# RWKV-7 decoder step: head norm split into the first 128 tokens and the rest, first loads in halves

## Chip, cores and metric

One core of one Trainium2 chip runs the whole step as one program. The metric is the device time in microseconds. The profile is of one more execution, with its own time.

## The reference

Two layers over 256 prompt tokens and 8 sample tokens (264 rows), model width 1024, all in float32. Layer 0 mixes with RWKV-7 (12 heads of 64), layer 1 with gated linear attention; beside each runs a 4-head attention over 256 memory tokens. After each mixer come the output projection and a mixture of 32 experts. The part that matters here is the end of the RWKV-7 mixer:

```python
S_fin, y = lax.scan(step, S0, ...)                       # recurrence over tokens, per head
mean = jnp.mean(y, -1, keepdims=True)                    # over the 64 columns of a head
var = jnp.mean(jnp.square(y - mean), -1, keepdims=True)
gn = ((y - mean) * lax.rsqrt(var + RWKV_GN_EPS)) * ln_g + ln_b
bonus = jnp.sum(r4 * k4 * r_k, -1, keepdims=True) * v4
out = (gn + bonus) * g
x = x + concat([out, mem_attention(...)]) @ w_out        # then norm, routing, experts
```

## The kernel before

Layout: activations stand transposed, 128 columns of the width on the partitions and 264 tokens along the free dimension, so the 768 mixer columns are six pairs of heads (`PAIRS`). Every engine has its program written out by hand; semaphores order them.

**Start.** SyncE's queue loads the memory tokens, two small gain vectors, the memory weights, x and the rest. TensorE transposes the memory tokens (`memory_T`), ScalarE scales and copies them (`mm_T`), and `memory0` multiplies them with the memory weights, once all eight copies are there.

**Recurrence.** The 256 prompt tokens go in four chunks of 64 (`NCH`). A chunk is a set of named rounds (N, NT, ..., U3, RHS, W1, S0, H1, H2, H3, Z, Y), each 24 or more small products of TensorE followed by a copy of ScalarE or an operation of VectorE out of two PSUM banks. `weave` writes the rounds of two chunks into each other; the list ORDER is what TensorE, ScalarE and VectorE each follow in order. Its 96 rounds use four pairs of banks in turn (`n % 4`). The last rounds, all of the last chunk, are U3, RHS, W1, Bn, S0, Kn, H1, PT, H2, QT, H3, Z, Y. Meanwhile GpSimd and VectorE step the state of the sample tokens (`pieces`, `sample_sum`); VectorE's last `sample_sum` stands between H2 and QT, GpSimd's last pieces end some 10 us earlier.

**Head norm.** After the last Y, for all 264 tokens: TensorE sums the heads' columns (`head_sums(vL, 3)`, six products with a block of ones), then makes the state output (24 products, `qn_ps` 4). VectorE subtracts the mean (L2050) and squares (L2052), TensorE sums the squares (`head_sums(TT[1], 4)`), ScalarE takes logarithm and exponential (L1623 to L1625), VectorE applies gates, inverse root and bias in two halves (L2053 to L2061: `half_mixed`, then T_MIXED, which is `t_dve` at 9).

**Output and experts.** `first_steps` multiplies the first 128 tokens with the attention part (the last two of eight steps) and, after `half_mixed`, with the first three; `output` does the rest, then the 8 sample tokens, then the other 128, with norm, router and routing in between. The experts' weights stream through SyncE's queue, in its order: after `qn_ps` 4 the norm's gain, the router's weights and the store of the sample state (L472); when that store has landed, the down weights of expert 1 (L478); after T_MIXED the weights of experts 0 and 2 and, as output tiles end, of expert 1; then `refill(3, 0, 0)`, whose first half waits for four of eight steps of expert 0's up product (L501).

Of the kernel before, what the change touches and what calls it, by code (L numbers as in the profile page):

```python
# [97 lines left out]
ORDER = weave()  # L98

# [35 lines left out]
mm_in mm_ss mm_rs memg_in memg_ps memg mm_T_ps mm_T mm_T1 kv_stored kv1_stored  # L135
# [3 lines left out]
half_rs half_mixed dec_in dec_mul dec_sum dec_half dec_vec x_out act_chain dve_chain pool_chain""".split()  # L139


def build(nc, A, O, dbg=None):
    with ExitStack() as ctx:
# [208 lines left out]

        block = ctx.enter_context(nc.Block())
# [28 lines left out]
        def _(sp):  # L382
# [12 lines left out]
            def load_memory(l):  # L395

                sp.dma_start(att[l][0], A["mem_prompt"][0].rearrange("(m p) d -> p m d", p=128)).then_inc(s["mm_in"], 16)
# [6 lines left out]
            def load_w_mem(l):  # L404

                load_chunk(lambda b: [k3(b, KT)], [A["w_mem_kv"][l].rearrange("(k p) n -> p k n", p=128)])
# [138 lines left out]
        def _(pool):  # L545
# [54 lines left out]
            def mixer0():  # L600
# [53 lines left out]

                pool.wait_ge(s["t_act"], T_STATE_OUT + 1)
# [72 lines left out]
        def _(pe):  # L728
# [49 lines left out]
            def memory_T():  # L778

                mem = att[0][0]  # L780
                pe.wait_ge(s["mm_in"], 16)
                for k in range(KT):
                    for m in range(2):
# [22 lines left out]
            def memory0():  # L806

                memT = att[0][2]
                pe.wait_ge(s["mm_T"], KT)
                w = k3(chunk_in(), KT)  # L810
                for m in range(2):
                    product(lambda k: memT[:, k, 128 * m:128 * (m + 1)], 128, lambda k: w[:, k, :], n=2 * MEMW)
# [186 lines left out]

            def mixer0():  # L1000
# [62 lines left out]
                def group(c, name, *terms):  # L1063

                    n = ORDER.index((c, name))
                    for o in NEEDS.get(name, ()):
                        pe.wait_ge(s["c_" + ROUNDS[o]], c_at(c, o, 1))
                    if n >= 4:
                        was = ORDER[n - 4]
                        pe.wait_ge(s["c_" + ROUNDS[was[1]]], c_at(*was, 1))  # L1070
                    last = [None, None]
                    for two in zip(HEADS[0::2], HEADS[1::2]):
                        for i, term in enumerate(terms):
                            for hf, q, u in two:
                                lt, rh = heads(term, u, 3 * hf + q)
                                last[hf] = pe.matmul(ps[2 * (n % 4) + hf][64 * u:64 * u + 64, C * q:C * (q + 1)], lt, rh,  # L1076
                                                     start=(i == 0), stop=(i == len(terms) - 1))
                    for hf in range(2):
                        last[hf].then_inc(s["c_ps"], 1)
# [4 lines left out]
                for c, name in ORDER:  # L1084
# [4 lines left out]
                    if (c, name) == (0, "NT"):  # L1089
                        pe.wait_ge(s["t_dve"], T_SCALED)  # L1090
                    if (c, name) == (NCH - 1, "Y"):
                        sample_out()
# [21 lines left out]
                head_sums(vL, 3)  # L1114
# [183 lines left out]
            for l in range(DEPTH):  # L1298
# [4 lines left out]
                (lambda: output(0, steps=range(3, KT - 2)), finish1)[l]()  # L1303
# [136 lines left out]
        def _(act):  # L1440
# [46 lines left out]
            def attention(l):  # L1487

                mem, gmem, memT, kvn, kT, qT, qs, smx, snx, ssm, srs, sc_s, sp_s, spT = att[l]
                if l == 0:  # L1490
# [4 lines left out]
                    act.wait_ge(s["mm_in"], 16)  # L1495
                    for m in range(2):
                        act.activation(h[:, m, :], mem[:, m, :], ACT.Square, scale=D ** -0.5, accum_out=mm_st[:, m:m + 1]).then_inc(s["mm_ss"], 1)
# [60 lines left out]
            def mixer0():  # L1558
# [43 lines left out]
                for c, name in ORDER:  # L1602
# [3 lines left out]
                    if (c, name) == (NCH - 1, "Y"):  # L1606
                        act.wait_ge(s["qn_ps"], 3)
# [4 lines left out]
                    for hf in range(2):  # L1612
                        act.wait_ge(s["c_ps"], c_ps_at(c, name, hf))
                        b = ps[2 * (ORDER.index((c, name)) % 4) + hf][:, 0:3 * C].rearrange("p (q n) -> p q n", q=3)
                        act.copy(to[:, 3 * hf:3 * hf + 3, :], b).then_inc(s["c_act"], 1)
# [5 lines left out]
                act.wait_ge(s["sum_ps"], 4)  # L1621
                for q in range(PAIRS):
                    link(act.activation(TT[1][:, q, :], ps[2 + q][:, 0:T], ACT.Ln, scale=1.0 / 64, bias=cst[:, 2:3]))  # L1623
                act.activation(TT[1][:, 0:3, :], TT[1][:, 0:3, :], ACT.Exp, scale=-0.5).then_inc(s["half_rs"], 1)
                act.activation(TT[1][:, 3:PAIRS, :], TT[1][:, 3:PAIRS, :], ACT.Exp, scale=-0.5).then_inc(s["t_act"], 1)  # L1625
# [120 lines left out]
        def _(dve):  # L1746
# [201 lines left out]
            vec = lambda at: vecT[:, at:at + PAIRS].unsqueeze(2).broadcast_to([128, PAIRS, T])  # L1948
            V_KK, V_KA, V_RK, V_LG, V_LB = 60, 66, 72, 78, 84

            def mixer0():
# [67 lines left out]
                for c, name in ORDER:  # L2019
# [3 lines left out]
                    for hf in range(2):  # L2023
                        dve.wait_ge(s["c_ps"], c_ps_at(c, name, hf))
                        b = ps[2 * (ORDER.index((c, name)) % 4) + hf][:, 0:3 * C].rearrange("p (q n) -> p q n", q=3)
# [19 lines left out]
                    if (c, name) in between:  # L2045
                        sample_sum(between[c, name])

                dve.wait_ge(s["sum_ps"], 3)
                for q in range(PAIRS):
                    link(dve.scalar_tensor_tensor(out=T0[:, q, :], in0=ps[2 + q][:, 0:T], scalar=-1.0 / 64, in1=vL[:, q, :], op0=ALU.mult, op1=ALU.add))  # L2050
                mark(dve.memset(sq[:, 0:1], 0.0), "t_dve", 7)
                mark(dve.tensor_tensor(T1, T0, T0, ALU.mult), "t_dve", 8)  # L2052
                link(dve.tensor_tensor(vld, vld, vec(V_LB), ALU.add))  # L2053
                dve.tensor_tensor(vld, vld, vg, ALU.mult)
                link(dve.tensor_tensor(vg, vg, vec(V_LG), ALU.mult))
                link(dve.tensor_tensor(T0, T0, vg, ALU.mult))
                for n, done in enumerate((("half_rs", 1), ("t_act", 7))):
                    half = slice(3 * n, 3 * n + 3)
                    dve.wait_ge(s[done[0]], done[1])
                    link(dve.tensor_tensor(T0[:, half], T0[:, half], T1[:, half], ALU.mult))  # L2060
                    last = dve.tensor_tensor(mixedT[:, half, :], T0[:, half], vld[:, half], ALU.add)  # L2061
                    if n == 0:
                        mark(last, "half_mixed", 1)
                mark(last, "t_dve", 9)
# [266 lines left out]
```

## Time and profile before

| | |
|---|---|
| time, median of 3 runs | 1434.06 us (1431.86 to 1434.8) |
| the profiled execution, its time | 1430.63 us |
| its span, first to last instruction | 1429.0 us |
| mean granted TensorE clock | 0.884 |
| busy: PE, DVE, ACT, POOL | 1092.0, 475.9, 253.1, 117.8 us |
| DMA over the span | 463.53 MB, 324 GB/s |

PE is TensorE's matmul row and PEld its weight loads, DVE is VectorE, ACT ScalarE, POOL GpSimd, SP SyncE; SPq is SP's queue, which issues DMAs. L12 is line 12 of the kernel. A float32 matmul shows as two instructions. Times are microseconds from the span's start, unless marked ns.

### The profile page before, as it was taken

How to read it: one execution, taken by the hardware profiler on the slowest of the kernel's cores; microseconds unless marked ns; L12 is line 12 of the kernel's file. 1: busy time of each engine (PE TensorE's matmuls, PEld its weight loads, DVE VectorE, ACT ScalarE, POOL GpSimd, SP SyncE). 2: the span in 40 equal slices, each digit the busy share in tenths (PEclk: the TensorE clock that was granted, in tenths of full speed). 3: DMA queues.
4: the chain of work that ended last, by engine and by line, in shares of the span. 5: the costliest groups of instructions: out<-in, count | busy, mean ns of one | idle time of the engine just before them, and what ended most of it. 6: DMA issues, size and time to landing. Idle time of an engine off the chain costs nothing.

```text
span 1429.0 us, 29665 instructions
## 1 busy us (share of the span) xinstructions
PE 1092.0 (76%) x12801; PEld 641.5 (45%) x12801; DVE 475.9 (33%) x1238; ACT 253.1 (18%) x667; POOL 117.8 (8%) x172
## 2 busy tenths in 40 slices
PE   6999998789666676666667899998666767667574
PEld 4577898455323233233334566655232333333242
DVE  3635565553212212112122443434212212122123
ACT  3223332211101101010112241111111010111112
POOL 3000396100000000000001010100000000000000
PEclk9999999898988878888887898999878888788788
DMA  9532500698999999999999155379999999999994
GB/s 334 164 103 71 122 4 4 212 422 346 427 427 432 427 429 428 427 432 427 428 427 337 45 155 170 117 321 422 428 425 429 429 427 431 427 428 430 426 428 207
DMA packets 70221, 463.53 MB, mean 324 GB/s; under 512 B 12050, under 2 KB 32796, under 8 KB 45116
## 3 DMA queue, kind: packets, MB, share of 16 engines
q1 hardware_dynamic: 68492, 456.01, 78.3%
q0 software_dynamic: 1648, 6.33, 1.6%
q8 instruction: 64, 1.05, 0.3%
q14 instruction: 17, 0.14, 0.0%
HBM read 455.73 MB, written 6.59 MB: 324 GB/s over the span
## 4 chain that ended last, share of the span: by engine, by line
PE 47%; DMA 44%; DVE 5%; issue 2%; ACT 1%; SPq 1%; POOLq 0%; DVEq 0%; POOL 0%; ACTq 0%
DMA slot<-in_exp_w_up 42%; PE bank L775 11%; PE bank L1282 6%; PE bank L1274 5%; PE bank L1076 5%; PE bank L1289 4%; PE bank L1139 3%; DMA slot<-in_exp_w_down 2%; PE bank L980 2%; PE bank L971 1%; PE bank L745 1%; PE bank L825 1%; PE bank L997 1%; PE bank L945 1%; SPq L376 1%
## 5 line engine op out<-in xcount | busy, mean ns | idle before, releaser
L1282 PE MATMUL bank<-slot,arena 128*32 128x256 f32 x3968 | 305.8, 434 | 217.9 <-DMA slot<-in_exp_w_up 217.2
L1282 PEld LDWEIGHTS bank<-slot,arena 128*32 128x32 f32 x3968 | 131.3, 123 | 369.0 <-issue 177.4
L1476 ACT COPY arena<-bank 32x256 f32<-32x256 f32 x252 | 91.6, 364 | 633.4 <-PE bank L1289 631.2
L1274 PE MATMUL bank<-h,arena 128*32 128x256 f32 x1536 | 140.7, 518 | 20.1 <-DVE arena L1833 20.1
L1837 DVE STREAM_TRANSPOSE arena<-bank 128x256 f32<-128x256 f32 x64 | 28.9, 451 | 337.2 <-PE bank L1274 337.2
L1289 PE MATMUL bank<-slot,arena 128*32 128x256 f32 x1984 | 121.4, 386 | 5.8 <-DMA slot<-in_exp_w_down 5.8
L1274 PEld LDWEIGHTS bank<-h,arena 128*32 128x32 f32 x1536 | 66.9, 150 | 87.4 <-issue 49.9
L1337 PE MATMUL bank<-arena 128*128 128x512 f32 x128 | 70.9, 640 | 32.8 <-ACT arena L1476 22.7
L590 POOL TENSOR_SCALAR arena<-arena 128x1 f32<-128x1 f32 (+2 forms) x18 | 4.6, 255 | 1027.5 <-ACT h L1453 988.5
L1289 PEld LDWEIGHTS bank<-slot,arena 128*32 128x32 f32 x1984 | 65.6, 113 | 52.2 <-issue 11.1
L2234 DVE TENSOR_TENSOR x<-bank,x 128x512 f32<-128x512 f32 x64 | 44.1, 691 | 125.2 <-PE bank L1337 124.9
L775 PE MATMUL bank<-slot 128*128 128x264 f32 x288 | 67.4, 390 | 0.7
L1842 DVE SCALAR_TENSOR_TENSOR arena<-arena,bank 128x128 f32<-128x128 f32 x64 | 18.5, 289 | 139.0 <-ACT arena L1467 138.5
L775 PEld LDWEIGHTS bank<-slot 128*128 128x128 f32 x288 | 53.8, 190 | 13.8 <-issue 2.0
L1337 PEld LDWEIGHTS bank<-arena 128*128 128x128 f32 x128 | 19.4, 188 | 63.6 <-DVE x L2234 29.2
L775 PE MATMUL bank<-hT,slot 128*96 128x264 f32 (+1 forms) x192 | 45.8, 399 | 1.4 <-ACT hT L1463 1.4
L1139 PE MATMUL bank<-slot,hT 128*128 128x384 f32 x128 | 43.1, 490 | 0.0
L1467 ACT ACTIVATE arena<-bank 128x128 f32<-128x128 f32 x64 | 17.8, 278 | 136.2 <-PE bank L1282 136.2
L775 PEld LDWEIGHTS bank<-hT,slot 128*96 128x96 f32 (+1 forms) x192 | 33.8, 179 | 12.2 <-ACT hT L1463 2.0
L1076 PE MATMUL bank<-slot 64*64 64x64 f32 x864 | 36.4, 226 | 3.2 <-DVE slot L2027 3.2
L1076 PEld LDWEIGHTS bank<-slot 64*64 64x64 f32 x864 | 32.6, 142 | 3.6 <-DVE slot L2027 3.6
L1139 PEld LDWEIGHTS bank<-slot,hT 128*128 128x128 f32 x128 | 23.8, 190 | 16.1 <-ACT slot L1484 0.8
(399 smaller groups left out, 1249.4 us busy)
## 6 DMA issues: line engine op xcount, KB each, us to landing
slot<-in_exp_w_up SPq DMA_DIRECT2D x124, 2048.0 KB, 21.4
slot<-in_exp_w_down SPq DMA_DIRECT2D x62, 2048.0 KB, 17.0
slot<-in_w_in SPq DMA_DIRECT2D x6, 1536.0 KB, 7.2
slot<-in_w_out SPq DMA_DIRECT2D x4, 2048.0 KB, 7.9
arena<-in_exp_w_up SPq DMA_DIRECT2D x4, 2048.0 KB, 25.9
slot<-in_w_in SPq DMA_DIRECT2D x3, 2048.0 KB, 10.4
slot<-in_w_in SPq DMA_DIRECT2D x5, 1024.0 KB, 7.9
slot<-in_w_mem_kv SPq DMA_DIRECT2D x2, 2048.0 KB, 13.9
```

Of the source, the lines that this page charges most:

```text
L775: last = pe.matmul(p[0:m, 0:n], w(k), rhs(k), start=(k == 0), stop=(k == kt - 1))
L980: last = pe.matmul(p[:, :], mixedT[:, k, c:c + m], buf[n][:, k, :], start=(k == 0), stop=(k == KT - 1))
L1076: last[hf] = pe.matmul(ps[2 * (n % 4) + hf][64 * u:64 * u + 64, C * q:C * (q + 1)], lt, rh, start=(i == 0), stop=(i == len(terms) - 1))
L1139: last = pe.matmul(p[:, 0:384], hT[:, k, 128 * t:128 * (t + 1)], buf[:, k, :], start=(k == 0), stop=(k == KT - 1))
L1274: last = pe.matmul(ps[0][strip * CAP:(strip + 1) * CAP, 0:DW], G[:, t, :], h[:, t, strip * DW:(strip + 1) * DW], start=(t == 0), stop=(t = ...
L1282: last = pe.matmul(ps[bank][strip * CAP:(strip + 1) * CAP, 0:2 * FW], xs[par][:, k, :], up_cols(wup[slot_j], k, strip), start=(k == 0), st ...
L1289: last = pe.matmul(ps[bank][strip * CAP:(strip + 1) * CAP, 0:DW], actT[:, f, :], down_unit(slot_j, f)[:, strip * DW:(strip + 1) * DW], sta ...
L1337: last = pe.matmul(ps[bank][:, :], S4T[:, c:c + 128], Y4[:, 512 * (n % 2):512 * (n % 2 + 1)], start=True, stop=True)
L1476: last = act.copy(Y4[CAP * j:CAP * (j + 1), DW * u:DW * (u + 1)], ps[6 + j % 2][CAP * u:CAP * (u + 1), 0:DW])
L1837: dve.transpose(xs[par], ps[0][:, 0:DW].rearrange("p (j k) -> p k j", k=KT)).then_inc(s_done, 1)
L1842: dve.scalar_tensor_tensor(out=ex, in0=ex, scalar=1.0, in1=gate, op0=ALU.add, op1=ALU.mult).then_inc(q[0], 1)
L2234: last = dve.tensor_tensor(x[:, t, cols], ps[bank][:, :], x[:, t, cols], ALU.add)
```

## The change

Head norm: the first 128 tokens (EARLY) are taken out of the norm after the last Y. Their head sums come before round Bn of the last chunk, their mean and squares on VectorE after its U3, the sums of squares before round PT, logarithm and exponential on ScalarE before its last Y copy. The last ten rounds use three pairs of banks instead of four, so that the fourth holds these sums. The gate products for all tokens (vld, vg) and the early tokens' own go from VectorE to GpSimd, after its last pieces. After the last round VectorE finishes the early tokens (`half_mixed`), then norms the other 136 (LATE). `first_steps` only does the attention part; tile 0's other six steps run in `output`, and T_MIXED is waited for after them.

First loads: the memory tokens come as two DMAs of 512 columns each, with a semaphore each; the memory weights of layer 0 as two DMAs of four of the eight row blocks; `memory0` starts with the first half and waits for each copy by itself.

```diff
 ORDER = weave()
+LAST_FOUR = (NCH - 1, "Bn")
+PAIR = [n % 4 for n in range(ORDER.index(LAST_FOUR))]
+PAIR += [(1, 0, 2)[n % 3] for n in range(len(ORDER) - len(PAIR))]
+def pair_user(n):
+    return max((k for k in range(n) if PAIR[k] == PAIR[n]), default=None)
...
+        EARLY, LATE = slice(0, 128), slice(128, T)
+        THREE = [slice(0, 3), slice(3, PAIRS)]
+        yc, yss = vkk, vb
+        early_ps = lambda hf: ps[6 + hf][:, 0:3 * N_EARLY].rearrange("p (q n) -> p q n", q=3)
+        late_ps = lambda b, hf: ps[b + hf][:, 0:3 * N_LATE].rearrange("p (q n) -> p q n", q=3)
...
# SyncE: load_memory, load_w_mem
+                for u, sem in enumerate(("mm_in", "mm_in_b")):
+                    cols = slice(u * D // 2, (u + 1) * D // 2)
+                    sp.dma_start(att[l][0][:, :, cols], ...[:, :, cols]).then_inc(s[sem], 16)
...
+                if l == 0:
+                    half = KT // 2
+                    sp.dma_start(k3(wch[BANK[0]], KT)[:, 0:half, :], w[:, 0:half, :]).then_inc(s["w_mem_a"], 16)
+                    load_chunk(lambda b: [k3(b, KT)[:, half:KT, :]], [w[:, half:KT, :]])
...
# GpSimd, mixer0, after its last pieces
+                pool.wait_ge(s["t_dve"], T_SCALED)
+                pool.wait_ge(s["pj_out"], 45)
+                link(pool.tensor_tensor(vld, vld, vec(V_LB), ALU.add))
+                link(pool.tensor_tensor(vld, vld, vg, ALU.mult))
+                pool.tensor_tensor(vg, vg, vec(V_LG), ALU.mult).then_inc(s["gated"], 1)
+                pool.wait_ge(s["gated"], 1)
+                pool.wait_ge(s["t_dve"], 7)
+                pool.tensor_tensor(yc[:, :, EARLY], yc[:, :, EARLY], vg[:, :, EARLY], ALU.mult).then_inc(s["e_gate"], 1)
...
# TensorE: memory0
-                pe.wait_ge(s["mm_T"], KT)
-                w = k3(chunk_in(), KT)
+                w = k3(wch[BANK[0]], KT)
+                pe.wait_ge(s["w_mem_a"], 16)
                 for m in range(2):
...
+                    for k in range(KT):
+                        if m == 0:
+                            pe.wait_ge(s["mm_T"], k + 1)
+                            if k == KT // 2:
+                                chunk_in()
...
# TensorE: head sums of a part of the tokens, rounds, tail
+            def early_sums(src):
+                for q in range(PAIRS):
+                    last = pe.matmul(early_ps(q // 3)[:, q % 3, :], block64[:, :], src[:, q, EARLY], start=True, stop=True)
+                last.then_inc(s["sum_ps"], 1)
...
+                    if (c, name) == LAST_FOUR:
...
+                        early_sums(vL)
+                    if (c, name) == (NCH - 1, "PT"):
+                        pe.wait_ge(s["t_dve"], 7)
+                        early_sums(yss)
...
-                head_sums(vL, 3)
+                pe.wait_ge(s["e_ln"], 1)
+                late_sums(vL, 4)
...
                 first_steps(0)
                 pe.wait_ge(s["t_dve"], 8)
-                head_sums(TT[1], 4)
+                late_sums(yss, 6)
                 first_steps(1)
                 pe.wait_ge(s["half_mixed"], 1)
-                first_steps(0, range(3))
-                first_steps(1, range(3))
-                pe.wait_ge(s["t_dve"], T_MIXED)
...
-                (lambda: output(0, steps=range(3, KT - 2)), finish1)[l]()
+                (lambda: output(0, lambda: pe.wait_ge(s["t_dve"], T_MIXED)), finish1)[l]()
...
# ScalarE, before the copies of the last Y
+                        act.wait_ge(s["sum_ps"], 4)
+                        for hf, three in enumerate(THREE):
+                            last = act.activation(yss[:, three, EARLY], early_ps(hf), ACT.Ln, scale=1.0 / 64, bias=cst[:, 2:3])
+                        last.then_inc(s["e_ln"], 1)
+                        act.wait_ge(s["e_ln"], 1)
+                        act.activation(yss[:, :, EARLY], yss[:, :, EARLY], ACT.Exp, scale=-0.5).then_inc(s["e_rs"], 1)
...
# VectorE, in the rounds and after them
+                    if (c, name) == (NCH - 1, "U3"):
+                        dve.wait_ge(s["sum_ps"], 3)
+                        for hf, three in enumerate(THREE):
+                            last = dve.scalar_tensor_tensor(out=yc[:, three, EARLY], in0=early_ps(hf), scalar=-1.0 / 64, in1=vL[:, three, EARLY], op0=ALU.mult, op1=ALU.add)
+                        link(last)
+                        mark(dve.tensor_tensor(yss[:, :, EARLY], yc[:, :, EARLY], yc[:, :, EARLY], ALU.mult), "t_dve", 7)
+                dve.wait_ge(s["e_rs"], 1)
+                dve.wait_ge(s["e_gate"], 1)
+                link(dve.tensor_tensor(yc[:, :, EARLY], yc[:, :, EARLY], yss[:, :, EARLY], ALU.mult))
+                mark(dve.tensor_tensor(mixedT[:, 0:PAIRS, EARLY], yc[:, :, EARLY], vld[:, :, EARLY], ALU.add), "half_mixed", 1)
+                dve.wait_ge(s["sum_ps"], 5)
...
+                mark(dve.tensor_tensor(yss[:, :, LATE], yc[:, :, LATE], yc[:, :, LATE], ALU.mult), "t_dve", 8)
+                link(dve.tensor_tensor(yc[:, :, LATE], yc[:, :, LATE], vg[:, :, LATE], ALU.mult))
+                dve.wait_ge(s["t_act"], 7)
+                link(dve.tensor_tensor(yc[:, :, LATE], yc[:, :, LATE], yss[:, :, LATE], ALU.mult))
+                mark(dve.tensor_tensor(mixedT[:, 0:PAIRS, LATE], yc[:, :, LATE], vld[:, :, LATE], ALU.add), "t_dve", 9)
```

`late_sums` is `early_sums` for the other 136 tokens; ScalarE takes their logarithm and exponential after the state copy, with a one-column logarithm ahead of them.

## Rows read from the trace of the kernel before

**Rows 1.** Windows: stretch, its length, busy time of each engine, clock, DMA share, GB/s.
```profile
279.00:320.00 41.00, 37.62 (x266) 22.43 (x264) 18.85 (x69) 5.19 (x10) 2.22 (x6) 0.92 1.00 422
320.00:331.00 11.00, 10.49 (x110) 5.55 (x114) 6.00 (x31) 0.49 (x4) 0.00 (x0) 0.60 0.43 172
...
345.00:700.00 355.00, 240.10 (x3122) 114.49 (x3114) 77.57 (x217) 43.59 (x126) 0.00 (x0) 0.86 1.01 428
```
**Rows 2.** Timeline of SyncE's queue: start, length, issue.
```profile
266.47 0.89 SPq L472 DMA_DIRECT2D out_sample_rwkv_S<-slot  x2
277.02 0.36 SPq L376 DMA_DIRECT2D slot<-in_exp_w_down  x1
278.40 0.93 SPq L371 DMA_DIRECT2D slot<-in_exp_w_up  x2
...
330.07 2.05 SPq L371 DMA_DIRECT2D slot<-in_exp_w_up  x2
```
**Rows 3.** Waits of SyncE's queue, 255 to 335 us: total, times, longest.
```profile
SPq L376 <- DMA out_sample_rwkv_S<-slot: 9.6, 1, 9.6
```
**Rows 4.** The chain of waits, 225 to 400 us: start, length, what.
```profile
258.23 2.92 PE bank L997 x12
...
276.40 7.66 PE bank L945 x12
284.05 5.15 PE bank L971 x12
...
300.70 1.71 PE bank L961 x16
```
**Rows 5.** Timeline of TensorE's matmuls at the start.
```profile
7.14 3.67 PE L784 MATMUL bank<-ident,arena 128*128 128x128 f32 x16
```
**Rows 6.** The chain of waits, 0 to 80 us.
```profile
1.93 4.86 DMA arena<-in_norm_ffn_g
...
9.64 3.04 ACT arena L1494 x8
...
12.76 13.99 PE bank L775 x32
```
**Rows 7.** What reads or writes the weights' area, 0 to 33 us.
```profile
L392 SPq DMA_DIRECT2D slot<-in_w_mem_kv x2: 424/2550/4677, 2.4 to 8.4; - x2
...
DMA to landing us min/median/max: 10.2/14.6/17.7
```
**Rows 8.** Timeline of TensorE, last rounds and tail.
```profile
241.29 0.87 PE L1076 MATMUL bank<-mixedT,arena 64*64 64x64 f32 x24
...
245.30 0.92 PE L1076 MATMUL bank<-slot 64*64 64x64 f32 x24 [0.20 <-DVE slot L2027]
...
262.62 1.98 PE L945 MATMUL bank<-slot,mixedT 128*128 128x512 f32 x4 [0.64 <-ACT arena L1618]
```
**Rows 9.** Timeline of VectorE, last rounds and tail.
```profile
244.50 0.75 DVE L2027 TENSOR_TENSOR slot<-bank,hT 128x192 f32<-128x192 f32 x2 [4.29 <-PE bank L1076]
...
246.32 0.75 DVE L2027 TENSOR_TENSOR hT<-bank,hT 128x192 f32<-128x192 f32 x2 [0.29 <-PE bank L1076]
...
269.59 1.80 DVE L2055 TENSOR_TENSOR slot<-slot,vecT 128x1584 f32<-128x1584 f32 x1
```
**Rows 10.** Groups by line and form, 258 to 276 us: busy, mean ns of one.
```profile
L2050 DVE SCALAR_TENSOR_TENSOR slot<-bank,slot 128x264 f32<-128x264 f32 x6 | 2.6, 432 | 6.1 <-PE bank L997 6.0
```
**Rows 11.** Timeline of GpSimd.
```profile
231.69 4.96 POOL L626 TENSOR_TENSOR slot<-slot,arena 112x512 f32<-112x512 f32 x4
...
269.66 2.26 POOL L701 TENSOR_TENSOR arena<-arena,mem_g 128x288 f32<-128x288 f32 x1 [4.43 <-DMA arena<-in_router_be]
```
**Rows 12.** Two lines by themselves: ns min/median/max, first and last start.
```profile
L701 POOL TENSOR_TENSOR arena<-arena,mem_g x2: 664/1463/2262, 269.7 to 927.9; 128x288 f32<-128x288 f32 x2
...
L2043 DVE TENSOR_TENSOR arena<-slot,dm x4: 558/1236/1316, 168.8 to 225.5; 128x384 f32<-128x384 f32 x4
```
**Rows 13.** Windows, with the granted clock before the DMA share.
```profile
250.00:257.00 7.00, 5.99 (x112) 5.99 (x114) 2.21 (x9) 0.39 (x2) 0.00 (x0) 0.52 0.23 62
```

More of the change, by code:

```diff
@@ L808, in memory0 @@
                 memT = att[0][2]
-                pe.wait_ge(s["mm_T"], KT)
-                w = k3(chunk_in(), KT)
+                w = k3(wch[BANK[0]], KT)
+                pe.wait_ge(s["w_mem_a"], 16)
                 for m in range(2):
-                    product(lambda k: memT[:, k, 128 * m:128 * (m + 1)], 128, lambda k: w[:, k, :], n=2 * MEMW)
+                    p = bank()
+                    for k in range(KT):
[3 more added lines that the diff above has]
+                                chunk_in()
+                        last = pe.matmul(p[:, 0:2 * MEMW], memT[:, k, 128 * m:128 * (m + 1)], w[:, k, :], start=(k == 0), stop=(k == KT - 1))
+                    tile_done(last)
                 small_T()
@@ L998, in head_sums, with late_sums @@
                 last.then_inc(s["sum_ps"], 1)
+            def early_sums(src):
+                for q in range(PAIRS):
+                    last = pe.matmul(early_ps(q // 3)[:, q % 3, :], block64[:, :], src[:, q, EARLY], start=True, stop=True)
+                last.then_inc(s["sum_ps"], 1)
+            def late_sums(src, b):
+                for q in range(PAIRS):
+                    last = pe.matmul(late_ps(b, q // 3)[:, q % 3, :], block64[:, :], src[:, q, LATE], start=True, stop=True)
+                last.then_inc(s["sum_ps"], 1)
             def mixer0():
@@ L1067, in group @@
                         pe.wait_ge(s["c_" + ROUNDS[o]], c_at(c, o, 1))
-                    if n >= 4:
-                        was = ORDER[n - 4]
+                    if pair_user(n) is not None:
+                        was = ORDER[pair_user(n)]
                         pe.wait_ge(s["c_" + ROUNDS[was[1]]], c_at(*was, 1))
@@ L1495, in attention @@
                     act.wait_ge(s["mm_in"], 16)
+                    act.wait_ge(s["mm_in_b"], 16)
                     for m in range(2):
@@ L1619, in mixer0 @@
                 last.then_inc(s["t_act"], 1)
[L1621 to L1625, printed above, removed]
+                act.activation(warm[:, 0:1], cst[:, 2:3], ACT.Ln)
+                act.wait_ge(s["sum_ps"], 6)
+                for hf, three in enumerate(THREE):
+                    link(act.activation(yss[:, three, LATE], late_ps(6, hf), ACT.Ln, scale=1.0 / 64, bias=cst[:, 2:3]))
+                act.activation(yss[:, :, LATE], yss[:, :, LATE], ACT.Exp, scale=-0.5).then_inc(s["t_act"], 1)
             def mixer1():
@@ L2046, in mixer0 @@
                         sample_sum(between[c, name])
[L2048 to L2063, printed above, removed]
@@ new lines, in mixer0 @@
+                dve.wait_ge(s["e_rs"], 1)
[3 more added lines that the diff above has]
+                dve.wait_ge(s["sum_ps"], 5)
+                for hf, three in enumerate(THREE):
+                    link(dve.scalar_tensor_tensor(out=yc[:, three, LATE], in0=late_ps(4, hf), scalar=-1.0 / 64, in1=vL[:, three, LATE], op0=ALU.mult, op1=ALU.add))
```

30 lines of the change are left out of this document (19 added, 11 removed).

## Prediction

> **What bounds the kernel now.** I began with the busy time by stretches, to see when the DMA engines are the limit. From 345 to 700 us, the experts of layer 0, their share is 1.01 at 428 GB/s: that stage lasts as long as its bytes take [rows 1]. From 279 to 320 us, while layer 0 still computes its output products and its routing, they are just as full (1.00) with the first experts' weights. In between, from 320 to 331 us, the share is 0.43: 0.57 x 11 = 6.3 us of idle time [rows 1]. So the end of layer 0 hangs on two things only: when the first stream starts, and how much of that hole stays open. Layer 1 follows it, and the change leaves it alone.
>
> Next the DMA queue. The hole ends with the issue at 330.07, the refill of expert 0's slot, which waits for four steps of expert 0's up product, hence for TensorE's whole chain of output, norm and routing. The stream starts at 277.02 and 278.40 [rows 2]; the first of these waited 9.6 us for the sample state's store (issued at 266.47) to land [rows 3]. So T_MIXED does not start the stream by itself: the store does, and its issue comes behind loads that wait for the last state products (qn_ps at 4).
>
> Then the chain of waits through the stretch that is changed. From 258.23, the first head sums, to 284.05 + 5.15 = 289.20, the last product of tile 0, are 31.0 us. In it twelve products of 512 columns take 7.66 us (0.64 each) after an idle TensorE and the next twelve 5.15 us (0.43) [rows 4].
>
> **The first loads.** TensorE ends the memory transposes at 7.14 + 3.67 = 10.8 [rows 5] and starts the memory product at 12.76, after all eight copies of ScalarE, of which the first is done near 10.0 [rows 6]. The memory weights land 10.2 us after their issue at 2.4, at 12.6 [rows 7]. With half of the weights and one copy enough, the product can start at 10.8: 1.9 us earlier at best. Against it stand two more issues in front of the two gain loads, on which TensorE's first instruction waits (1.93 + 4.86) [rows 6], up to 0.5 us. Also the transposes run at 0.23 us each, slower than later ones of the same shape; if the first products still share that slowness, half of the 1.9 is lost. Bounds 0 and -1.9; I take -1.2, since both deductions are likely and neither eats it all. Everything up to the recurrence is one TensorE chain, so it passes on. The Trainium skill (DMA: Bandwidth & Descriptors, Bandwidth) speaks against halving: it wants at least 1 MiB in a DMA for 75% of peak, and the memory halves are 512 KB. By it the gain here could be nil and the time 1.2 us longer; no row shows such halves.
>
> **The last rounds.** Two groups of six head sums, 128 columns wide, enter TensorE's order. Each is 12 instructions. Bounds: 0.107 each, as in the 16 of 36 columns in 1.71 us, and 0.243 each, as in the 12 of 264 columns in 2.92 us [rows 4]; the stream of columns should count, so 0.12, or 1.45 us a group. The first group goes in front of Bn, which started at 241.29 [rows 8], and pushes it, S0, Kn and H1 by 1.45. VectorE was idle for 4.29 us before H1's addition [rows 9]; in that hole it now centres (two instructions of 384 columns, by 0.43 for 264 [rows 10] about 0.56 each) and squares 768 columns, which is ready to begin at 244.1.
>
> There it meets GpSimd, which was free after 231.69 + 4.96 = 236.65 [rows 11] and now has three products of 1584 columns, one after another. Their price: 0.664 us for 288 columns alone [rows 12], and 1.24 for 512 [rows 11], thus 2.3 to 2.4 ns a column; with a part that does not grow with the columns, down to 1.6 for the forms with a broadcast. They end, in turn, at 239.5 to 240.5, 243.0 to 244.4, 245.9 to 248.2. VectorE and GpSimd do not work at once on SBUF operands: VectorE's addition of 384 columns took 0.56 alone and 1.24 to 1.32 beside GpSimd's products [rows 12], and GpSimd's 288 columns, issued at 269.66 beside a VectorE product that began at 269.59 and lasted 1.80, took 2.26 instead of 0.66 [rows 9, 11, 12]: it waited for that product's end. So the square waits for the rest of GpSimd's instruction: 0.3 us if the second one is just ending, 1.8 to 4 behind the third. I take 1.8, by the lower prices, since two of the three have the broadcast form. The Trainium skill (SBUF — State Buffer, SBUF: two separate sides) states this as a rule: the shared port pair is locked for the whole instruction and the loser blocks. The rows agree for waits up to 1.6 us; by their largest VectorE wait alone (0.76) the rounds would grow 2.7 instead of 3.8 and the time be 1.1 us shorter.
>
> The squares are then ready at 246.9, and the second group stands in TensorE's order before PT: it runs to 248.35, PT and H2 follow, H2 0.75 behind PT, starting at 249.1 instead of 245.30 [rows 8]. From H2's addition (246.32 [rows 9]) on, all is 3.8 us later: the sample sum, QT, H3, Z, Y. Without the wait for the port it is 2.65; with the longest 5.7. Three bank pairs in place of four add nothing: each reused pair was emptied at least a round earlier, under the inserted sums. ScalarE's new logarithms and exponentials lie in its hole between the copies of Kn and Y.
>
> **The tail.** Six sums of 136 columns (1.5 us) replace six of 264 (2.92): -1.4 for the state products behind them. So the sample store, and the stream behind it, shift by -1.2 + 3.8 - 1.4 = +1.2 us. TensorE's chain from the first sums on is now 1.5 + 1.5 (state products and their copy, 261.15 to 262.62 [rows 4, 8]) + 1.7 + 1.5 + 1.7 (first steps and second sums) + 24 x 0.43 = 18.2 us instead of 31.0: it no longer waits for logarithm, exponential and gating, and no idle time lets the clock fall. half_mixed needs only the early gate and inverse root, both done near 250, while VectorE is still in the rounds. The other tokens' norm ends near 273, under tile 0's products and before the store lands, so it delays neither. TensorE's chain gains 12.8 - 3.8 + 1.2 = 10.2 us and the first refill is issued at 319.9.
>
> **The sum.** The stream is continuous from 278.2; without the hole's early dips it would run out at about 325.9, six microseconds after the first refill is queued. The hole closes: -6.3. With the shift of the start, -6.3 + 1.2 = -5.1 us. Against the profiled execution's own 1430.63 us that is 1425.5; the median of the runs shown is 3.43 us above that execution, so I give 1434.06 - 5.1 = 1429.0. Of the 10.2 us that TensorE gains, half buys nothing.
>
> **Rivals.**
> *The port costs nothing.* GpSimd's second product ends after 244.1 and VectorE gets in before the third. Rounds +2.65: 1427.8. For it: the two times are within a microsecond of each other. Against: the broadcast forms are cheap in the rows.
> *The port costs more.* GpSimd is slower, VectorE stands until 247.8 with H1's addition queued behind the square, and TensorE idles 3 us before the second sums. Rounds +5.7: 1430.9; and if its clock falls, as it did in the 7 us after the sample sum (granted 0.52, the 1.2 GHz level, from 250 on [rows 13]), some 2.3 more: 1433.2.
> *Slower: the gate comes late.* VectorE waits for e_gate in order, in front of the other tokens' norm. At 2262/288 = 7.85 ns a column [rows 12], GpSimd's 5520 columns take 43 us and the gate comes at 280; tile 0's products then end at 292.5, 2.1 us later than now after the front's gain: 1436.2. It decides from a gate at 278, 7.5 ns a column. Against it: that price was paid beside VectorE's long SBUF products, and in the rounds GpSimd's 512 columns kept to 1.24.
> *The hole stays.* If the refill is held by something that does not move with TensorE's chain, only the later start is left: 1435.3. Against it: the queue's wait there is for the up product.
>
> **How the numbers follow.** Forecast (1427 to 1431 with the front's bounds) 0.47; no port cost 0.20; more port cost 0.18, half of it with the fallen clock; late gate 0.07; hole stays 0.08. Faster by over 0.2% (2.9 us, about what can be told from no change) means under 1431.2: the first two, the cheaper half of the third, and a little: 0.77. Slower, above 1436.9: the worse half of the last two, 0.08. The rest, 0.15, is the same. For 8 in 10 the range takes in the port's bounds with the clock, and both ends of the front: 1425.0 to 1433.5.
>
> **What would show it.** Right: the DMA share between the stream's start and 700 us has no hole; the stream starts about 1 us later than 277.0; tile 0's products end some 10 us earlier at 0.43 each; the square of the first 128 tokens lasts well over a microsecond or starts late; Z begins near 253.6. Wrong: a remaining hole, an e_gate that VectorE waits for, H1's addition late by over 4 us, a granted clock at its lower level in tile 0's products, or a memory product that still starts at 12.7.

## The result, and the profile after

The changed kernel takes 1423.51 us (median of 8 runs, 1419.46 to 1428.86); the kernel before, run beside it, 1432.06 (8 runs). The ratio is 0.9942, 95% interval 0.9924 to 0.9959: 8.3 us shorter, 5.9 to 10.9. Forecast were 1429.0 and, in the sum, -5.1. The profiled execution took 1423.58 us.

Windows of the changed kernel, as in [rows 1]:

```profile
279.00:320.00 41.00, 36.87 (x361) 23.13 (x363) 22.92 (x93) 5.69 (x14) 2.22 (x6) 0.92 0.97 405
320.00:331.00 11.00, 10.32 (x195) 5.98 (x191) 5.62 (x21) 2.02 (x6) 0.00 (x0) 1.00 1.02 422
345.00:700.00 355.00, 236.43 (x2994) 110.81 (x2994) 75.58 (x210) 41.58 (x120) 0.00 (x0) 0.84 1.01 428
```

The hole is gone: 1.02 at 422 GB/s from 320 to 331 us, where 0.43 at 172 stood. SyncE's queue, as in [rows 2]:

```profile
268.87 0.90 SPq L500 DMA_DIRECT2D out_sample_rwkv_S<-slot  x2
279.41 0.36 SPq L396 DMA_DIRECT2D slot<-in_exp_w_down  x1
279.86 0.85 SPq L391 DMA_DIRECT2D slot<-in_exp_w_up  x2
...
318.90 2.05 SPq L391 DMA_DIRECT2D slot<-in_exp_w_up  x2
```

The store goes out 2.4 us later than in [rows 2], the first refill 11.2 earlier. TensorE's tail, where [rows 4] had 31.0 us with two idle stretches:

```profile
261.75 1.63 PE L1054 MATMUL bank<-slot,block 128*128 128x136 f32 x12 [0.67 <-issue]
263.31 0.92 PE L1183 MATMUL bank<-dm,gain 64*64 64x64 f32 x24
264.87 1.98 PE L990 MATMUL bank<-slot,mixedT 128*128 128x512 f32 x4 [0.64 <-ACT arena L1688]
266.69 1.55 PE L1054 MATMUL bank<-arena,block 128*128 128x136 f32 x12
268.08 1.88 PE L990 MATMUL bank<-slot,mixedT 128*128 128x512 f32 x4
269.79 10.46 PE L1016 MATMUL bank<-slot,mixedT 128*128 128x512 f32 x24
```

From 261.75 to 280.25 are 18.5 us (forecast 18.2), the 24 instructions of the products (two to a product) at 0.43 to 0.44 each. In the last rounds VectorE's square (L2120) met GpSimd's third product, which ran from 242.87 for 2.83 us:

```profile
242.85 1.02 DVE L2118 SCALAR_TENSOR_TENSOR arena<-bank,slot 128x384 f32<-128x384 f32 x2 [2.90 <-PE bank L1048]
243.91 2.61 DVE L2120 TENSOR_TENSOR arena<-arena 128x768 f32<-128x768 f32 x1
246.55 0.75 DVE L2095 TENSOR_TENSOR slot<-bank,hT 128x192 f32<-128x192 f32 x2
```

On TensorE the two inserted groups of sums (L1048) and, as the last line, round Z:

```profile
241.13 1.60 PE L1048 MATMUL bank<-slot,block 128*128 128x128 f32 x12
242.67 0.92 PE L1133 MATMUL bank<-mixedT,arena 64*64 64x64 f32 x24
...
246.57 1.60 PE L1048 MATMUL bank<-arena,block 128*128 128x128 f32 x12 [0.75 <-DVE arena L2120]
248.11 0.91 PE L1133 MATMUL bank<-arena 64*64 64x64 f32 x24
...
254.60 2.83 PE L1133 MATMUL bank<-slot 64*64 64x64 f32 x48 [2.97 <-DVE slot L2095]
```

Z in the kernel before, and VectorE's last operation of the norm there:

```profile
251.01 2.82 PE L1076 MATMUL bank<-slot 64*64 64x64 f32 x48 [2.97 <-DVE slot L2027]
```

```profile
277.39 0.98 DVE L2061 TENSOR_TENSOR mixedT<-slot 128x792 f32<-128x792 f32 x1
```

The front seemed to give almost nothing. TensorE's matmuls at the start:

```profile
7.38 3.68 PE L822 MATMUL bank<-ident,arena 128*128 128x128 f32 x16
10.84 14.13 PE L856 MATMUL bank<-slot,arena 128*128 128x512 f32 x32
```

The product begins 1.9 us earlier than in [rows 6], but of that 0.24 us were left at 65 us. And between the last down weights of layer 0 (issued at 740.39; before 744.29) and the end, 3.1 of the 7.0 us between the two spans appeared in work that had not been touched. Those were the two questions for the experiments.

### The profile page after: what moved, and what is told of

Same layout as the page of the kernel before. It is cut to its first block, busy times and chain, and to the rows that moved or that the text cites. A ratio compares the mean times of both kernels' runs of the same rounds, so it can differ in the third digit from the quotient of the medians.

```text
span 1422.0 us, 29723 instructions
## 1 busy us (share of the span) xinstructions
PE 1089.8 (77%) x12825; PEld 641.4 (45%) x12825; DVE 471.0 (33%) x1233; ACT 255.1 (18%) x668; POOL 127.2 (9%) x176
## 3 DMA queue, kind: packets, MB, share of 16 engines
q8 instruction: 64, 1.05, 0.3%
## 4 chain that ended last, share of the span: by engine, by line
PE 47%; DMA 44%; DVE 6%; issue 2%; SPq 1%; ACT 1%; POOL 0%; POOLq 0%; DVEq 0%; ACTq 0%
DMA slot<-in_exp_w_up 42%; PE bank L812 10%; PE bank L1345 7%; PE bank L1337 5%; PE bank L1133 4%; PE bank L1352 4%; PE bank L1202 3%; PE bank L1025 2%; PE bank L1016 1%; DMA slot<-in_exp_w_down 1%; PE bank L856 1%; PE bank L870 1%; SPq L396 1%; PE bank L782 1%; DVE arena L2084 1%
## 5 line engine op out<-in xcount | busy, mean ns | idle before, releaser
L1912 DVE SCALAR_TENSOR_TENSOR arena<-arena,bank 128x128 f32<-128x128 f32 x64 | 18.5, 289 | 140.0 <-ACT arena L1530 139.6
```

The source lines that it names most:

```text
L1912: dve.scalar_tensor_tensor(out=ex, in0=ex, scalar=1.0, in1=gate, op0=ALU.add, op1=ALU.mult).then_inc(q[0], 1)
```

## The experiments

Each ran with the kernel before beside it (medians 1432.25 to 1432.36 us of 20 to 29 runs). The diffs are shortened to the lines that matter. From each trace five landmarks are taken: A, the start of ScalarE's exponential of the decay rows just before the recurrence; B, the issue of the sample state's store; C, expert 0's first up weights; R, the first refill; D, the last down weights of layer 0; and the end of the span.

| run | median us | ratio (95%) | A | B | C | R | D | end |
|---|---|---|---|---|---|---|---|---|
| before | 1432.06 | | 133.97 | 266.47 | 278.40 | 330.07 | 744.29 | 1429.0 |
| e8_before_again | one run, 1435.27 | | 140.27 | 272.27 | 283.90 | 334.81 | 748.93 | 1433.6 |
| e1_front_only | 1430.4 | 0.998 (0.9959 to 1.0) | 133.45 | 264.69 | 276.45 | 329.35 | 743.60 | 1429.1 |
| e4_before_store_early | 1432.76 | 1.0006 (0.9989 to 1.0024) | 135.30 | 255.86 | 279.98 | 331.22 | 745.39 | 1430.2 |
| e9_before_warm | 1431.51 | 1.0005 (0.9985 to 1.0025) | 135.89 | 268.08 | 279.97 | 331.60 | 745.84 | 1430.6 |
| after | 1423.51 | 0.9942 (0.9924 to 0.9959) | 133.73 | 268.87 | 279.86 | 318.90 | 740.39 | 1422.0 |
| e7_after_again | 1423.95 | 0.9953 (0.9934 to 0.9973) | 132.98 | 266.41 | 277.39 | 318.07 | 736.62 | 1420.0 |
| e2_norm_only | 1426.91 | 0.9966 (0.995 to 0.9982) | 135.24 | 270.20 | 281.20 | 320.21 | 741.57 | 1423.5 |
| e10_after_gap | 1425.39 | 0.9966 (0.9946 to 0.9987) | 135.35 | 270.73 | 281.69 | 320.69 | 740.25 | 1424.1 |
| e6_wait_all | 1426.32 | 0.9958 (0.9943 to 0.9974) | 132.97 | 267.88 | 278.89 | 326.07 | 739.89 | 1424.0 |
| e11_port_free | one run, 1425.78 | | 134.24 | 268.91 | 279.92 | 321.13 | 739.38 | 1424.1 |
| e3_after_store_early | 1421.47 | 0.9917 (0.9892 to 0.9941) | 133.06 | 257.50 | 276.50 | 318.11 | 736.27 | 1420.7 |
| e5_up_first | 1423.62 | 0.9938 (0.9915 to 0.996) | 132.75 | 268.09 | 273.02 | 320.45 | 736.02 | 1423.0 |
| e12_early_free | 1421.67 | 0.9926 (0.9902 to 0.995) | 133.51 | 257.47 | 275.98 | 318.22 | 736.28 | 1421.6 |

**The two halves of the change, each alone.** e1 puts the first loads' part into the kernel before, e2 takes it out of the changed one:

```diff
-  sp.dma_start(att[l][0], mem)
+  sp.dma_start(att[l][0][:, :, cols], mem[:, :, cols])   # two, one semaphore each
-  pe.wait_ge(s["mm_T"], KT); w = k3(chunk_in(), KT)
+  pe.wait_ge(s["w_mem_a"], 16)                            # then one copy per step
```

> The kernel before with the halved first loads alone. Theory (lost to the clock): the memory product starts 1.7 to 1.9 us earlier than 12.76, but TensorE then enters the second layer's memory product and the cache scores earlier, meets the lower clock level there for longer, and from 65 us on is at most 0.3 us ahead; the sample state's store is issued within 0.3 us of 266.47 and the time within 1 us of the kernel before (ratio 0.999 to 1.001). Rival (the gain passes on, as the prediction had it): 1.2 to 1.8 us earlier at every later landmark, the store at 264.7 to 265.3, the first refill at 328.3, the time 1.2 to 1.8 us shorter.

> The changed kernel with its first loads whole again, as before. Theory (the norm part does it all): the early norm adds 3.8 us to the rounds, the sample state's store is issued at 269.1 (0.24 later than 268.87), the DMA stream has no hole, and the time is within 1 us of the changed kernel: 7 to 8 us under the kernel before by the times so far, of which 3.9 lie at the last down weights of layer 0. Rival (the halves carry a share): 1.2 to 1.8 us longer than the changed kernel, with the store at 270.1 to 270.7.

By the store e1 sided with the rival (264.69), but not all of that is the front: at A it is only 0.5 us ahead of the first trace of before, 1.3 of the store's 1.8 came between A and B, which the edit leaves alone, and at the refill 0.7 were left (its time, 1.9 us shorter, has an interval from 5.9 shorter to none). In e2 A is 1.5 us and the store 1.33 us later than in the changed kernel, and the time is 3.4 us longer, with intervals that just overlap. So the halves very likely carry a share; the theory that the clock ate it was built on one pair of traces.

**The same kernels once more.**

> The changed kernel once more, for a second trace of it and more times. Theory (what the first pair of traces showed beyond layer 0's 3.9 us is the TensorE clock's level at a few places, which differs from execution to execution): columns at 68 us between 66.9 and 67.6, the store at about 268.9 plus or minus 0.7, the last down weights 460.4 after the up weights, but the rest behind them anywhere from 681.5 to 685. Rival (the rest is a property of the changed kernel): 681.6 to 682 again behind the last down weights.

> The kernel before once more, for a second trace of it. Theory (its first trace was a lucky one in the front): TensorE's copies at 68 us between 67.8 and 69.2, the store at 266.5 to 267.9, the first refill at 330 to 331.3, the last down weights 414.2 after it, 684 to 685.5 behind them. Rival (the first trace is the kernel's own): all landmarks within 0.3 us of it.

Both landed outside what was expected: e8's store came 4.4 us behind the upper bound, e7's 1.8 us ahead of the lower one. The memory product tells why one pair was not enough. The two rows in question, e8:

```profile
6.67 3.67 PE L784 MATMUL bank<-ident,arena 128*128 128x128 f32 x16
13.78 16.61 PE L775 MATMUL bank<-slot,arena 128*128 128x512 f32 x32 [3.43 <-DMA slot<-in_w_mem_kv]
```

and e2, with whole loads as well:

```profile
6.56 3.67 PE L813 MATMUL bank<-ident,arena 128*128 128x128 f32 x16
12.18 15.82 PE L804 MATMUL bank<-slot,arena 128*128 128x512 f32 x32 [1.95 <-ACT arena L1541]
```

The kernel before has 13.97 us in its first trace, 16.61 in e8, and 15.66 in e4; with halved loads it is 13.90 to 15.18 in eight traces. e8's waits were longer too. So the first trace of before was a quick one in exactly the place that the change improves. e7 repeats the changed kernel's time within 0.5 us, but its tail behind D is 683.4 and not 681.6: the rival of e7 falls.

**What the idle stretch in front of the product costs.** e9 fills it in the kernel before, e10 brings it back into the changed one:

```diff
 # e9, memory_T
+  for n in range(10):
+      pe.transpose(ps[7][:, 0:128], mem[:, 0, 0:128], ident[:, :])
 # e10, memory0
+  pe.wait_ge(s["mm_T"], KT)
   pe.wait_ge(s["w_mem_a"], 16)
```

> The kernel before with ten more transposes of the same tile behind the sixteen of the memory, into a bank that nothing reads yet: they fill the 2 to 3.4 us in which TensorE waited for the memory product's operands. Theory (after that idle stretch the product's first instructions run at the lower clock level: 15.7 to 16.6 us in three of four executions with whole loads, 13.9 to 15.2 in six with halved ones, which have no such stretch): the product starts at 12.3 to 13.0 as before, but lasts 13.7 to 14.5 and ends at 26.2 to 27.5 in place of 28.3 on average; the time 1 to 1.5 us under the kernel before. Rival (the product is slow because transfers run beside it): 15.5 us again, end near 28, no shorter time.

> The changed kernel, halved loads and all, with the memory product held until all eight copies of ScalarE are done, as before. Theory (of what the halves gain, half is the earlier start and half is that no idle stretch comes in front of the product): it starts at 12.2 to 13.0, lasts 15 to 16.6 us in most executions and ends near 28; the time is 2 to 3 us over the changed kernel, as with whole loads (1426.9). Rival (only the earlier start counts): 14 us, end at 26.5, 1.2 us over the changed kernel.

e9:

```profile
10.31 2.34 PE L788 MATMUL bank<-ident,arena 128*128 128x128 f32 x10
13.17 13.97 PE L775 MATMUL bank<-slot,arena 128*128 128x512 f32 x32 [0.52 <-DMA slot<-in_w_mem_kv]
```

e10, and then its windows of TensorE alone (busy time, instructions, granted clock, DMA share, GB/s):

```profile
12.43 15.70 PE L857 MATMUL bank<-slot,arena 128*128 128x512 f32 x32 [2.23 <-ACT arena L1558]
```

```profile
12.00:14.00 2.00, 1.57 (x3) 0.79 1.03 411
14.00:16.00 2.00, 2.00 (x3) 0.50 1.06 316
16.00:18.00 2.00, 2.00 (x5) 0.86 1.09 353
18.00:20.00 2.00, 2.00 (x6) 1.00 1.08 373
```

The two runs agree with the theory: without the idle stretch 13.97 us under the same transfers (the DMA engines busy 1.05 to 1.09 of 14 to 18 us in both runs), with it 15.70 at a granted clock of 0.50, the 1.2 GHz level, and three instructions in two microseconds in place of six. One trace of each proves little, since the kernel before once had 13.97 with the stretch in place.

All fourteen traces together say more. In each of them the first record of the granted clock is one of the full level. With halved loads and no stretch it begins at 9.7 to 13.1 us (eight traces), in e9 at 12.8. With the stretch it begins at 11.3 (the first trace of before), 15.8 (e4), 15.9 (e2) and 19.1 (e8); in e10 it begins at 9.7, and the clock falls to 0.50 from 13.1 to 16.6. Ahead of that record a window reads 1.00 for want of any, as in e8, where the product's pace up to 18 us is half of the later one:

```profile
14.00:16.00 2.00, 2.00 (x3) 1.00 1.06 360
16.00:18.00 2.00, 2.00 (x3) 1.00 1.07 331
18.00:20.00 2.00, 2.00 (x5) 1.00 1.08 368
20.00:22.00 2.00, 2.00 (x6) 1.00 1.05 385
```

So the clock fell only in e10; in e2, e4 and e8 it had, by the pace, not yet risen. Of the part of the product that lies ahead of the rise, half is lost: in e8 this part is 19.09 - 13.78 = 5.31 us, and 13.97 + 5.31/2 is 16.63, measured 16.61. The same sum fits all fourteen traces to 0.1 us. Halved loads pay too, 0.9 us in e5 and 1.2 in e7, but whole loads in four of five traces with the stretch pay 1.7 to 2.6.

e9's time did not follow, though (0.9985 to 1.0025): in its trace what it gained at 27 us was lost again between 53 and 62 us, where the clock was granted at 0.63, 0.50 and 0.73 (before: 0.94, 0.50, 0.99). From the product's end to A the fourteen traces take 107.2, 108.8 or 109.9 us (six, six and two); e9 and five of the eight with halved loads and no stretch have 108.8, the first trace of before 107.2. e10 is 1.4 to 1.9 us over the changed kernel by the medians, with an interval that doesn't separate 1.2 from 3; at A it stands where whole loads do.

**Which chain ends layer 0.** e3 and e4 issue the sample state's store right behind the second output weights, in the changed kernel and in the one before; e5 issues expert 0's weights in front of the wait for the store; e6 makes TensorE wait for the whole norm.

```diff
 # e3, e4: moved up, in front of the wait for qn_ps 4
+  sp.dma_start(state(O["sample_rwkv_S"])[u], wch[2][sample_rows[u], :])
   sp.wait_ge(s["qn_ps"], 4)
 # e5
+  load_up(sp, 0, 0, l, ...); load_down(sp, 0, 0, l, s["wdn0"])
   sp.wait_ge(s["dec_out"], 32); load_down(sp, 1, 1, l, s["wdn1"])
 # e6, in front of tile 0's output
   pe.wait_ge(s["half_mixed"], 1)
+  pe.wait_ge(s["t_dve"], T_MIXED)
```

> The changed kernel with the sample state's store issued right behind the second output weights, in front of the loads that wait for the last state products. Theory (after the change the stream of experts alone sets the end of layer 0): the store is issued near 258.1 and lands near 268, expert 1's down weights start then, expert 0's up weights at 274.1 when the other tokens' norm ends; the first 18.9 MB then run out near 314 to 320, the first refill stays at 318.9 and a hole of 1 to 5 us opens in front of it, so the last down weights are issued 3.5 to 4.5 us earlier than in the changed kernel (740.4) and the time is as much shorter. Rival (TensorE's chain up to the first refill still sets the rest): the hole grows by what the start gains, the last down weights stay at 740 and the time is that of the changed kernel.

> The kernel before with the sample state's store moved in the same way. Theory (before the change TensorE's chain up to the first refill sets the rest): expert 1's down weights load some 11 us earlier, expert 0's up weights still at 278.4, where the norm ends; that is worth 3.5 us of the stream, but the first refill stays at 330.1 and the hole grows by as much: last down weights at 744.3 and the time within 1 us of the kernel before. Rival (the stream's start is what counts): the time is 3.5 us shorter.

> The changed kernel with expert 0's up and down weights issued as soon as the other tokens' norm ends, in front of the wait for the sample state's store; expert 1's down weights then wait for the store. Theory (the last down weights of layer 0 come 460.4 us after the stream's start or 414.2 us after the first refill, whichever is later): the up weights are issued at 274.2 in place of 279.9, and share the DMA engines with the rest of the store (1.5 MB, half of it still to go, some 2 us); the stream is 3.5 to 5.5 us earlier, the first refill stays near 318.9, the last down weights are issued at 735 to 737 in place of 740.4, and the time is 3.5 to 5.5 us under the changed kernel's 1423.5. Rival (the DMA engines were not free while the store ran, or the refill decides): under 1 us.

> The changed kernel with TensorE held in front of tile 0's output products until the other tokens' norm is done too, as the kernel before held it: about 4 us later on TensorE's chain (274.2 in place of 269.9), nothing else changed. Theory (the refill may come as late as 740.4 - 414.2 = 326.2 before it decides, against 318.9): the first refill goes to about 323, the last down weights stay at 740.4 and the time is that of the changed kernel within 1 us. Rival (TensorE's chain still counts): 4 us longer.

With the old norm D comes 414.1 to 414.3 us after R in all five traces, whatever C does (e4's down weights for expert 1 were issued 2.7 us earlier, the up weights not at all: no gain, as the theory had it). With the new norm D comes 458.6 to 460.5 after C and 418.1 to 421.5 after R in seven traces (all but e5 and e6). e6 delays R by 7.2 us, not 4. Tile 0's products end 5.2 later, for behind TensorE's idle 4.29 us they also ran at a lower clock (granted 0.79 from 270 to 278, 1.00 in the changed kernel):

```profile
273.30 12.12 PE L1016 MATMUL bank<-slot,mixedT 128*128 128x512 f32 x24 [4.29 <-DVE mixedT L2134]
```

The other 2.0 us came behind them, where the clock was granted at 0.62 from 308 to 326 (0.79 from 303 to 319 in the changed kernel). Still D stays at 739.89, 461.0 behind C and so 1.4 us more than the mean of 459.6, with R at 326.07 just where 414 us behind it begin to decide. So by D some 7 of the 11 us that TensorE gained bought 1.4 us or nothing. The medians of e6 and the changed kernel differ by 2.4 to 2.8 us, more than the 1 us expected, with overlapping intervals; D doesn't show them, and that a part of them comes from the wait is not ruled out.

e3 gained 2.2 us at D over the mean of the two traces of the changed kernel (0.3 over e7 alone) and 2.0 to 2.5 in the medians, less than was forecast, and with intervals that overlap. Its queue shows why the stream could not start at 274:

```profile
263.37 0.36 SPq L496 DMA_DIRECT2D gain<-in_norm_ffn_g  x1
263.78 3.19 SPq L497 DMA_DIRECT2D arena<-in_router_wg  x1
267.01 4.12 SPq L498 DMA_DIRECT2D arena<-in_router_we  x1
271.17 4.28 SPq L499 DMA_DIRECT2D arena<-in_router_bg  x1
275.49 0.43 SPq L500 DMA_DIRECT2D arena<-in_router_be  x1
275.97 0.43 SPq L396 DMA_DIRECT2D slot<-in_exp_w_down  x1
```

Behind the store, three small issues take 11.6 us where in the changed kernel they took 3.6 (264.65 to 268.39). e5 misses too: the up weights go out at 273.02, but the issue takes 4.08 us, and from 274 to 280 the DMA engines are busy all the time and move 262 GB/s in all, beside the rest of the store:

```profile
268.00:274.00 6.00, 6.00 (x15) 2.66 (x14) 2.65 (x5) 2.46 (x3) 1.27 (x1) 1.00 0.81 200
274.00:280.00 6.00, 6.00 (x52) 2.93 (x54) 1.44 (x3) 0.00 (x1) 0.00 (x0) 1.00 1.00 262
```

Its C to D is 463.0, and its time that of the changed kernel.

**The port.** e11 holds GpSimd's third product behind the square; e12 is e3 with the same edit.

```diff
-  pool.tensor_tensor(vg, vg, vec(V_LG), ALU.mult).then_inc(s["gated"], 1)
-  pool.wait_ge(s["gated"], 1)
   pool.wait_ge(s["t_dve"], 7)
+  pool.tensor_tensor(vg, vg, vec(V_LG), ALU.mult).then_inc(s["gated"], 1)
+  pool.wait_ge(s["gated"], 1)
```

> The changed kernel with GpSimd's third product of 1584 columns held until VectorE has squared the first 128 tokens. Theory (the square's 2.61 us were 1.65 of waiting for that product's end): the square lasts 0.96, H1's addition starts 1.65 earlier behind it, the second sums 0.75 earlier (TensorE idled that long in front of them), and the gate is done 2.8 us after the square, near 249.5, still ten microseconds before VectorE asks for it. From the second sums on everything is about 0.75 earlier, the sample state's store too: 135.1 less 0.75 behind ScalarE's exponential of the decay rows, which 133.0 to 133.7 had in the traces of the changed kernel. Rival (the square is slow by itself): 2.6 us again and nothing moves.

> The changed kernel with the earlier store of the sample's state (as run alone before: 1421.5 us) and GpSimd's third product behind the square. Theory: the gains add, 0.75 us to the one that the store alone gave; the last down weights at 735 to 736.5 and the time near 1420.7. Rival (the first refill now decides, at 318 + 414.2 = 732): no more than the store alone, or the 0.75 on TensorE's chain as well, which comes to the same within what can be told.

VectorE in e11:

```profile
244.30 1.02 DVE L2118 SCALAR_TENSOR_TENSOR arena<-bank,slot 128x384 f32<-128x384 f32 x2 [3.32 <-PE bank L1048]
245.35 0.96 DVE L2120 TENSOR_TENSOR arena<-arena 128x768 f32<-128x768 f32 x1
247.37 0.75 DVE L2095 TENSOR_TENSOR slot<-bank,hT 128x192 f32<-128x192 f32 x2 [1.06 <-PE bank L1133]
```

In e11 the square lasts 0.96: 1.65 of the 2.61 were the wait for GpSimd, and H1's addition now waits for TensorE instead. That is the rule of the Trainium skill (SBUF — State Buffer, SBUF: two separate sides) which the prediction weighed, and it holds here for a wait of 1.65 us. In e12, from the first sums to the second are 4.62 us (241.29 to 245.91), in the changed kernel 5.44 (241.13 to 246.57): 0.82 shorter, where 0.75 were forecast (e11: 4.61). At the store this did not arrive in e11: it comes 134.67 behind A, where 134.35 was forecast and e7 has 133.43 without the edit. In the time it cannot be told: e12's 1421.67 is e3's 1421.47. Both medians lie under those of the kernel before and the changed one; against the changed one the intervals overlap.

## Why the prediction was wrong

The direction and the mechanism of the norm's part were right; the gain was 8.3 us where the sum had 5.1, and the time lay below the range. The front's term was mis-sized, with its mechanism seen only in part, and so were two smaller terms. By stages, as means over the traces that have the part in question (e9 and e10 are left out of the first row, and runs that move the store, the up weights, the port or the refill out of the rows that these change):

| stage | old | new | difference | forecast |
|---|---|---|---|---|
| start to A (whole loads or halves) | 136.20 (4 traces) | 133.34 (8) | -2.9 | -1.2 |
| A to B (rounds, sums, state products) | 131.98 (4) | 134.86 (6) | +2.9 | +3.8 - 1.4 |
| B to C | 11.80 (4) | 10.99 (5) | -0.8 | 0 |
| C to D (the hole) | 465.99 (4) | 459.63 (5) | -6.4 | -6.3 |
| D to the end | 684.89 (5) | 684.04 (9) | -0.9 | 0 |

The differences add up to -8.0, against 8.4 to 8.6 by the medians.

**Failed: the front, "Bounds 0 and -1.9; I take -1.2".** It measured -2.9 on these means, outside its bounds. The prediction saw that the transposes ran slowly and counted this against the halved version alone: if its first products shared the slowness, half of the 1.9 was lost. In e5 and e7 they did, by 0.9 and 1.2. What it left out is that whole loads pay more for the same thing: TensorE idles 2 to 3.4 us before the product, and in four of five traces with such a stretch the first part of it runs at the lower level, which costs 1.7 to 2.6 us. e10 shows that level in the record; e9, where the stretch is filled, has none of it. The trace of before, the only one that the prediction had, was of an execution in which the product ran in 13.97 us. The one of 140.27 weighs much in the mean of four; without it the front's gain is 1.5 us at A (at the product's end it is 28.3 against 24.8, without e8 27.6 against 24.8), so this term is clear in sign, its mechanism is seen in the traces one by one, and its size is known only to about a microsecond. Of the 3.5 us at the product's end 0.6 are taken back before A, where the clock falls. That the idle stretch is what puts the rise off is not shown beyond this count of traces; the first trace of before had the stretch and no delay.

**Failed: nothing between the store and the stream.** In [rows 2] the up weights were issued at 278.40, 1.38 behind the down weights, because the norm ended later than the store landed (VectorE's last operation, 277.39 + 0.98). The sum moved the stream with the store alone. With the norm off that path they follow by 0.45: 0.8 us.

**Mis-sized: the base.** The 3.43 us between the profiled execution and the median of three runs were added to the sum. With 20 to 29 runs the median is 1432.3, so 1.8 us of the 5.5 between 1429.0 and 1423.5 lie there. With 1.7 for the front, 0.8 for the up weights and 0.9 behind D, less 0.5 that A to B took beyond its forecast, 4.7 are accounted for; the 0.9 may be chance, and the rest is open.

**Right, and shown.** Rounds +3.8 in the forecast: Z began at 254.60 against 251.01, 3.8 later by A. That the sum fits so well is partly luck: the two groups of sums cost 1.54 us each, 3.1 where 2.65 were forecast, and the port held TensorE for 0.75, not 1.15. VectorE's own wait for it is there (e11), 1.65 of the 1.8 taken. The hole closes (-6.4 for -6.3), and by D half or more of TensorE's gain buys little or nothing (e6). The gate was ready at 248.5, ten microseconds before VectorE asked: the slower rival had no ground. The Trainium skill's wish for at least 1 MiB in a DMA (DMA: Bandwidth & Descriptors, Bandwidth) spoke against the halves. They cost little here: the transposes begin 0.24 us later on the mean (7.01 in nine traces, 6.77 in five with whole loads), within the 0.5 allowed. The product starts as soon as the transposes end, at 10.3 to 10.8 in eight traces; only e11 waits for the first half of the weights, 0.17 us (it landed 7.4 us after its issue in the changed kernel, the whole after 10.2 [rows 7]).

**Layer 1.** That it only follows can't be refuted: D to the end is 681.6 to 687.0 us in nine traces with the new norm and 684.7 to 685.5 in five with the old. The 3.1 us of the first pair were mostly chance; a difference of a microsecond stays open.

## What to carry to other kernels

Before a term is sized from one trace, look whether its neighbours run at the speed that the same shape has elsewhere, and ask whether this execution was a usual one: here the only trace of before hid the larger part of the front's gain. When two chains end a stage, write both down (R + 414 and C + 460 here); then it is plain how much of a gain on one is worth having, and that the next gain lies on the other. An earlier DMA issue is worth little if a store at half the rate is still under way: e3 and e5 got half or none of what their start times promised.

## What the runs showed of the hardware

- After TensorE's idle 2.23 us in e10 the clock was granted at 0.50 in 14:16, and full from 18 on. The first clock record begins at 9.7 to 19.1 us; ahead of it the windows say 1.00 although the instructions come at three in two microseconds (e8), so there the pace tells more than that figure.
- From 268 to 274 us, mostly the sample state's store, the DMA engines were busy 0.81 to 0.94 of the time at 200 to 217 GB/s (before, after, e2, e5, e7); expert weights fill them at 428.
- GpSimd's products of 1584 columns took 2.83 us with a broadcast operand and 3.54 with two full ones, 1.8 and 2.2 ns a column.
- Whole stretches shift from execution to execution by the clock: in e7 it stayed at 1.00 from 250 to 262 us, where the first trace of the changed kernel has 0.72, and A to B was 1.7 us shorter.
